# Layer norm of the convolution: channel blocks added up on VectorE before the multiplication with ones

### What is the reference?

```python
def conformer_conv(a, conv_w, conv_b, norm_g, norm_b, w_o):
    gl = a[..., :CONV_WIDTH] * jax.nn.sigmoid(a[..., CONV_WIDTH:])
    y = lax.conv_general_dilated(gl, conv_w[:, None, :], window_strides=(1,),
                                 padding=[(CONV_PAD, CONV_PAD)],
                                 dimension_numbers=('NWC', 'WIO', 'NWC'),
                                 feature_group_count=CONV_WIDTH) + conv_b
    y = jax.nn.silu(layer_norm(y, norm_g, norm_b))
    return y @ w_o

def layer_norm(x, g, b):
    mu = jnp.mean(x, axis=-1, keepdims=True)
    var = jnp.mean(jnp.square(x - mu), axis=-1, keepdims=True)
    return (x - mu) * lax.rsqrt(var + EPS) * g + b

...
    # three branches, each with its gate
    return (ga * a_out + gg * g_out + gc * c_out) @ w_out
```

### Which lines change?

After the convolution VectorE adds the eight blocks into a ninth slot (the last block's input, which is free then), and TensorE multiplies that one block with ones. In the norm VectorE adds the squares of the blocks into the first of them, each addition behind ScalarE's square, in turn with the centring of later blocks, and TensorE multiplies the total with ones. The counts of two semaphores grow by one for the new totals.

```diff
--- before.py
+++ after.py
@@ -223,10 +223,10 @@
         s_bo_ps = signal("bo_ps", *BR)
         s_bo_sb = signal("bo_sb", *BR)
         s_merged = signal("merged", *BR)
-        s_conv_ready = signal("conv_ready", *[KT] * DEPTH)
+        s_conv_ready = signal("conv_ready", *[KT + 1] * DEPTH)
         s_mean_ps = signal("mean_ps", *[1] * DEPTH)
         s_mean_sb = signal("mean_sb", *[1] * DEPTH)
-        s_centred = signal("centred", *[KT] * DEPTH)
+        s_centred = signal("centred", *[KT + 1] * DEPTH)
         s_squared = signal("squared", *[KT] * DEPTH)
         s_var_ps = signal("var_ps", *[1] * DEPTH)
         s_std_sb = signal("std_sb", *[1] * DEPTH)
@@ -2256,12 +2256,11 @@
                     run = 3 * l + b
                     if b == 2:
 
-                        pe.wait_ge(*s_conv_ready.at(l, KT))
+                        pe.wait_ge(*s_conv_ready.at(l, KT + 1))
                         pe.wait_ge(*s_bg_sb.at(run - 1, KT))
-                        for j in range(KT):
-                            for v, (a, m) in enumerate(streams(l)):
-                                last = pe.matmul(bank(4 + v, m), ones[:, :], conv_slot(j, v * (TOK + 2 * PAD), m),
-                                                 start=j == 0, stop=j == KT - 1)
+                        for v, (a, m) in enumerate(streams(l)):
+                            last = pe.matmul(bank(4 + v, m), ones[:, :], conv_slot(KT, v * (TOK + 2 * PAD), m),
+                                             start=True, stop=True)
                         last.then_inc(s_mean_ps.sem, 1)
                     for c in range(2):
                         if b == 2 and c:
@@ -2275,12 +2274,11 @@
                                     pe.wait_ge(*s_std_sb.at(l, 1))
                                 product(4 + 2 * (j % 2), slot, j % 4, ht, streams(l)).then_inc(s_bg_ps.sem, 1)
                                 if j == 5:
-                                    pe.wait_ge(*s_squared.at(l, KT))
+                                    pe.wait_ge(*s_centred.at(l, KT + 1))
                                     pe.wait_ge(*s_bg_sb.at(run, 6))
-                                    for i in range(KT):
-                                        for v, (a, m) in enumerate(streams(l)):
-                                            last = pe.matmul(bank(6 + v, m), ones[:, :], u_cm[:, i, a:a + m],
-                                                             start=i == 0, stop=i == KT - 1)
+                                    for v, (a, m) in enumerate(streams(l)):
+                                        last = pe.matmul(bank(6 + v, m), ones[:, :], u_cm[:, 0, a:a + m],
+                                                         start=True, stop=True)
                                     last.then_inc(s_var_ps.sem, 1)
                             pe.wait_ge(*s_conv_cm.at(l, KT))
                         else:
@@ -2427,6 +2425,11 @@
                     step.then_inc(s_conv_ready.sem, 1)
                     dve.wait_ge(*s_conv_ready.at(l, j + 1))
                     ch.leave(KT)
+                total = conv_slot(KT, 0, n)
+                ch.link(tt(total, conv_slot(0, 0, n), conv_slot(1, 0, n), ALU.add))
+                for j in range(2, KT):
+                    step = tt(total, total, conv_slot(j, 0, n), ALU.add)
+                    ch.link(step) if j < KT - 1 else step.then_inc(s_conv_ready.sem, 1)
 
             def conv_norm(l):
                 dve.wait_ge(*s_mean_ps.at(l, 1))
@@ -2435,12 +2438,22 @@
                     last = ts(kt[:, 0, a:a + m], bank(4 + v, m), 1.0 / DM, None, ALU.mult)
                 last.then_inc(s_mean_sb.sem, 1)
                 dve.wait_ge(*s_mean_sb.at(l, 1))
-                dve.wait_ge(*s_conv_ready.at(l, KT))
+                dve.wait_ge(*s_conv_ready.at(l, KT + 1))
+
+                def add_square(j):
+                    dve.wait_ge(*s_squared.at(l, j + 1))
+                    total = u_cm[:, 0, 0:NT[l] * P]
+                    step = tt(total, total, u_cm[:, j, 0:NT[l] * P], ALU.add)
+                    ch.link(step) if j < KT - 1 else step.then_inc(s_centred.sem, 1)
+
                 for j in range(KT):
                     for v, (a, m) in enumerate(streams(l)):
                         slot = conv_slot(j, v * (TOK + 2 * PAD), m)
                         last = tt(slot, slot, kt[:, 0, a:a + m], ALU.subtract)
                     last.then_inc(s_centred.sem, 1)
+                    if j >= 2:
+                        add_square(j - 1)
+                add_square(KT - 1)
                 dve.wait_ge(*s_std_sb.at(l, 1))
                 ch.link(dve.reciprocal(kt[:, 1, 0:NT[l] * P], kt[:, 1, 0:NT[l] * P]))
                 dve.wait_ge(*s_squared.at(l, KT))
```

### What does the profiler show before the change?

One profiled execution on the slowest core, in us unless ns is written; L12 is line 12 of the kernel. 1 busy time (PEld: TensorE's weight loads), 2 busy tenths in 40 slices (PEclk: granted clock), 3 DMA queues, 4 the chain that ended last, 5 costly groups with the idle time before them and its releaser, 6 DMA issues.

```text
span 4234.3 us, 35844 instructions
## 1 busy us (share of the span) xinstructions
PE 4020.3 (95%) x13369; PEld 2246.3 (53%) x13369; DVE 2040.3 (48%) x3763; ACT 882.0 (21%) x1756; POOL 391.1 (9%) x252
## 2 busy tenths in 40 slices
PE   6999889999999999998999999999999899699999
PEld 3344555555554545454445444446665458556665
DVE  1130440699211455657125169405666355545666
ACT  2110530000121211113115100113111333242111
POOL 1110000154111000000000014220000000100000
PEclk8999999999999999999999999999999999799999
DMA  6551001111111211111120122122222201101222
GB/s 214 199 198 61 20 6 58 42 60 40 54 46 55 65 52 59 60 60 63 60 79 1 45 80 80 60 76 93 80 100 80 77 31 40 50 21 68 92 80 80
DMA packets 124948, 294.48 MB, mean 70 GB/s; under 512 B 5130, under 2 KB 13370, under 8 KB 124800
## 3 DMA queue, kind: packets, MB, share of 16 engines
q1 hardware_dynamic: 107824, 236.58, 15.9%
q0 software_dynamic: 16976, 55.84, 3.9%
HBM read 290.23 MB, written 2.18 MB: 69 GB/s over the span
## 4 chain that ended last, share of the span: by engine, by line
PE 88%; DVE 5%; ACT 3%; DMA 2%; issue 1%; POOL 0%; DVEq 0%; SPq 0%
PE psum L357 30%; PE psum L2048 30%; PE psum L2107 12%; PE psum L2042 3%; PE psum L1018 2%; PE psum L2152 2%; DMA sb_rc<-in_ada_b 1%; PE psum L2135 1%; ACT sb_rc L1807 1%; PE psum L2093 1%; DMA sb_ring<-in_ada_w 1%; PE psum L1117 1%; ACT sb_rb L1807 1%; PE psum L1137 1%; PE psum L2136 1%
## 5 line engine op out<-in xcount | busy, mean ns | idle before, releaser
L2048 PE MATMUL psum<-sb_ht,sb_ring 128*128 128x512 f32 (+1 forms) x2448 | 892.6, 526 | 2.1 <-DVE sb_kvt L2435 2.1
L2048 PEld LDWEIGHTS psum<-sb_ht,sb_ring 128*128 128x128 f32 x2448 | 463.5, 190 | 426.4 <-issue 407.0
L2423 DVE SCALAR_TENSOR_TENSOR sb_rc<-sb_rc,sb_vec x960 | 475.6, 573 | 0.0
L357 PE MATMUL psum<-sb_ring,sb_rc 128*128 128x512 f32 x868 | 391.8, 593 | 7.5 <-DVE sb_rc L503 7.5
L1807 ACT ACTIVATE sb_rc<-psum 128x512 f32<-128x512 f32 (+3 forms) x330 | 166.7, 525 | 1099.1 <-DVE sb_ra L519 308.1
L2107 PE MATMUL psum<-sb_ring,sb_ht 128*128 128x512 f32 x832 | 363.3, 597 | 5.3 <-DVE sb_rc L2467 3.6
L357 PE MATMUL psum<-sb_ht,sb_ring 128*128 128x256 f32 (+1 forms) x1152 | 306.4, 416 | 0.0
L1807 ACT ACTIVATE sb_kvt<-psum 128x512 f32<-128x512 f32 (+2 forms) x197 | 99.5, 533 | 948.6 <-PE psum L2048 788.1
L2048 PE MATMUL psum<-sb_rc,sb_ring 128*128 128x512 f32 (+1 forms) x768 | 276.7, 522 | 4.3 <-ACT sb_rc L1807 2.5
L357 PEld LDWEIGHTS psum<-sb_ring,sb_rc 128*128 128x128 f32 x868 | 164.5, 190 | 216.6 <-issue 204.2
L2107 PEld LDWEIGHTS psum<-sb_ring,sb_ht 128*128 128x128 f32 x832 | 157.9, 191 | 209.4 <-issue 207.5
(11 more groups left out here) (357 smaller groups left out, 4451.6 us busy)
## 6 DMA issues: line engine op xcount, KB each, us to landing
sb_ring<-in_w_in SPq DMA_DIRECT2D x37, 2048.0 KB, 8.0
sb_ring<-in_w_ff SPq DMA_DIRECT2D x32, 2048.0 KB, 8.1
sb_rc<-in_ada_w POOLq DMA_DIRECT2D x20, 2048.0 KB, 8.3
sb_ring<-in_w_ffn SPq DMA_DIRECT2D x16, 2048.0 KB, 7.9
sb_ring<-in_w_out SPq DMA_DIRECT2D x6, 2048.0 KB, 8.1
sb_ring<-in_ada_w SPq DMA_DIRECT2D x4, 2048.0 KB, 12.9
sb_ring<-in_w_gmlp_o SPq DMA_DIRECT2D x4, 2048.0 KB, 8.1
sb_ring<-in_w_attn_o SPq DMA_DIRECT2D x4, 2048.0 KB, 7.9
```

Source lines behind the costliest of these rows:

```text
L357: last = pe.matmul(bank(to, width), left[k], right[k], start=k == 0, stop=k == depth - 1)
L2048: last = pe.matmul(bank(b + v, m), ring[:, slot, k, j * P:(j + 1) * P], rhs[:, k, a:a + m], start=k == 0, stop=k == KT - 1)
L2423: step = stt(conv_slot(j, a, m), conv_slot(j + 1, a + k, m), vec[:, j, k:k + 1], conv_slot(j, a, m), op0=ALU.mult, op1=ALU.add)
```

### How fast was the old version?

| | us |
|---|---|
| median of 3 runs | 4227.44 |
| lowest, highest | 4223.62, 4227.65 |
| profiled execution, its time | 4236.1 |
| profiled execution, its span | 4234.3 |

### Did it help?

Change in run time: -0.27%.

The changed kernel takes 4217.73 us (median of 16 runs, 4212.26 to 4221.23); the kernel before, 4227.17 us in the same sessions. The ratio of the runs is 0.9973, 95% interval 0.9965 to 0.998, which on 4227.17 us is 11.4 us faster, between 8.5 and 14.8. (The two medians differ by 9.4 us, the two means by 11.3.) The kernel is faster, as forecast. The median is 1.7 us above the upper end of my range (4216), and the gain is 11.4 us where I had summed 18. The profiled execution's span is 4217.1 us. The 4234.3 us of before must not be set against it: that execution took 4236.1 us, 9 us more than its kernel's median.

The account below looks back on a forecast made before the run. The prediction took TensorE to bound the kernel where the change acts, with both sums over channels in the chain of waits. Its terms were 9.2 + 6.2 + 5.6 - 3 = 18 us, so 4209.5 us, range 4203 to 4216.

Parts of the forecast that it names:

- 9.2 + 6.2 us: Variance sums of the norm, first and second layer: seven eighths of each TensorE sum goes, 9.2 and 6.2 us gained.
- ScalarE's late squares leave room for the additions: Norm: additions and centrings alternate with the squares while TensorE does two products, 14 us of room for about 9 needed.
- First layer's mean: First layer's sum for the mean: it would end before GpSimd's last merge, which ends at 1110.5 against 1116.2, gaining 5.6 us.
- a loss of 3 us: Second layer's mean: nothing to gain, and additions on VectorE disturb GpSimd's merges; 3 us taken as lost.
- the second case: Second layer's mean: GpSimd slips in between dependent additions, the additions are late and TensorE loses about 1 us.
- price of 0.69 us for an addition: Second layer's mean: seven additions on VectorE at 0.69 us each go on for 4.9 us after the convolution.
- 5.6 - 3 us: Mean sums of both layers: 5.6 us gained in the first, 3 us lost in the second.
- The strongest case against: VectorE-ScalarE hand-overs make both variance sums 14 us later than room allows, second layer loses 4.9: about 4240 us; slower, chance 0.02.

### Why the kernel got 11.4 us faster and not 18

**Main cause of the gain: the sum of squares.** In both layers TensorE was what the chain of waits went through there, and nothing else ended later, so all the time taken off was gained: the sum went from 10.56 to 1.53 us in the first layer and from 7.11 to 1.10 in the second, 15 us. With this part of the change alone the kernel took 0.9972 of before (0.9962 to 0.9982), as much as with the whole change (0.9973, 0.9965 to 0.998). The prediction took seven eighths of both sums off, 9.2 + 6.2 us, and had this term right, and also that ScalarE's late squares leave room for the additions: in the second layer the seven additions and five centrings took 8.2 us (forecast about 9), the last addition ended at 2739.5, and the sum began at 2744.15.

**First layer's mean: start of the next product right, its clock missed (below).** The sum shrank by more than could be gained, from 10.34 to 1.45 us, because VectorE's copy of the mean also waits for GpSimd's last merge. The forecast took 5.6 us for it, and the gate product behind it starts 5.6 us earlier: it now follows the merge.

**Second layer's mean: the wait was right in size by luck.** Forecast was a loss of 3 us, as a middle between two cases: VectorE's additions keep GpSimd out of its merges (4.9), or GpSimd slips in and TensorE loses 1. What came was nearest to the second case, at three times its price. Both engines went on, taking turns, one operation of each every 1.67 us: an addition took 1.65 us instead of 0.69, a merge operation 1.59 to 1.71 instead of 1.27. That the price was also met by the middle of the two cases was luck, and the forecast's price of 0.69 us for an addition held only while GpSimd rested: additions of 798 columns in the first layer took 0.99 us then, and up to 2.48 beside a merge. The additions ended 11.7 us after the convolution instead of 4.9, and TensorE waited 8.00 us for them. The gate product started 3.2 us later than before. With TensorE's clock kept up (below) it was 2.3 us later, 10.05 us after its predecessor against 7.74; these 2.3 us are the contention's, as seven additions of 0.69 us would by estimate have ended at 2689.2, well ahead of the merges. With six of the seven additions left out the merges took 1.27 us again and the product started as early as before, 7.7 us after its predecessor. The Trainium skill, "GPSIMD Engine Reference", Specifications, has GpSimd's SBUF interfaces shared with VectorE, with contention from VectorE instructions that have two SBUF inputs; the additions have two, and the traces agree, with slowing by 1.3 for GpSimd and 2.4 for VectorE.

**What the sum left out: TensorE's clock, 5.9 us.** This is the step that failed. The forecast's sum took the mean's part as a gain of 5.6 - 3 us: it counted what the mean's shorter sum gives and never asked what TensorE does in the time until the next product. It stood idle for 4.66 us in the first layer (1.21 before) and 8.00 in the second (0.88 before). Its granted clock then fell to 1.2 GHz, a mean of 0.53 and 0.58 over the first 7 us of the products that follow, where it had been 1.00. The six gate products took 65.19 us instead of 62.17 and 44.31 instead of 41.45: 3.0 + 2.9 us. Also the mean's own matmul ran at half clock in the second layer (2.09 us, granted clock 0.50); with the clock kept up the product started 0.9 us earlier, which is part of the 3.2 us above. What shows the cause is the kernel with the whole change and useless matmuls in the idle time, four in the first layer and ten in the second: clock 1.00, six products 62.16 and 41.44 us, and 0.9958 of before (0.9944 to 0.9971), 6.4 us faster than the change. With too many such matmuls, which held the products up by 3 and 8 us, the six products took 62.08 and 41.36 us, and the kernel 0.9981. The Trainium skill, "TensorE: Matmul & The Clock Gate", Why this matters for your kernels, advises against idle gaps between bursts of matmuls, since they bring the clock back to the lower level; this case agrees.

So by the local lengths the mean part was no gain of 2.6 us but a loss of 3.5: 5.6 gained, 3.0 + 2.9 + 3.2 lost. Alone it left the kernel at 1.0008 of before (0.9999 to 1.0017): a gain of 2.6 us (0.9994) is excluded, a loss is likely but not shown by the whole time. The sum of all terms, 15 - 3.5 = 11.5 us, lies in the middle of what was measured, 8.5 to 14.8 us; closer than that the runs do not tell.

**The strongest case against**, costly hand-overs between ScalarE and VectorE at each square, did not occur: in the second layer an addition and a centring alternate every 1.33 us, no more than the two operations of 0.69 us take by themselves.

Left open: squares alone should give 15 us by the local lengths and gave 11.8, within the interval. Two profiles of the unchanged kernel differ by 11 us in span, with the granted clock behind the second layer's norm at 0.95 in one and 0.97 in the other, so the times of whole runs do not resolve the difference. Filling the waits with useful work was not tried.

### What carries over to other kernels?

Work taken off TensorE is worth its time only while TensorE has the next matmul ready: where the following product waits for another engine, first see what ends last there, then what the idle time does to the clock behind it. Splitting a change by place pays: one of its two halves carried the gain, the other half brought none. Before moving work to VectorE, look at what GpSimd does in the same microseconds, and price both at their contended durations.

### What did the runs show of the hardware?

- At the mean of either layer, TensorE's idle times of 4.66 to 9.34 us each brought the lower clock level (in the changed kernel a mean of 0.53 and 0.58 over 7 us behind them), with 2.2 to 3.0 us lost in the products; those of 1.24 us and less did not. Matmuls whose results nobody reads kept the clock up and made the kernel 6.4 us faster.
- VectorE and GpSimd working in SBUF at the same time: VectorE's additions of 128x512 in float32 went from 0.69 to 1.65 us, GpSimd's operations from 1.27 to between 1.59 and 1.71, one of each every 1.67 us. Beside the convolution, in which VectorE was busy for 12.00 of 12.00 us, it looked otherwise: one GpSimd product of 512 columns was held for 17.25 us (17.28 in the kernel before). Whether the short pauses between dependent additions make the difference, or the kind of operation, was not tested.
- A float32 matmul of the program is two records in the trace, 0.86 us together at 512 columns and full clock.
